# Casting the projection weights of the stick-breaking heads on GpSimd instead of VectorE

## The diff under test

The tiles in question are those whose cast falls beside the stick-breaking heads, from tile 7 on, 22 in all. They are cast by GpSimd, which counts them on a semaphore of its own; TensorE and the loads wait on the one of the two semaphores that belongs to the tile.

```diff
+        sb_casts = [w_index(it) + 2 for g in range(NSB) for it in plan.tensor[g]
+                    if it[0] != "z" and it[1] in "kqv" and it[-1] == 0 and it[2] == 0 and w_index(it) >= 5]
+        cast_no, pool_cast_no = {}, {}
         for j in range(3, NW):
-            if not direct(j):
+            if j in sb_casts:
+                pool_cast_no[j] = len(pool_cast_no) + 1
+            elif not direct(j):
                 cast_no[j] = len(cast_no) + 1
...
+        def cast_done(e, j):
+
+            if j in pool_cast_no:
+                e.wait_ge(s_castp, pool_cast_no[j])
+            else:
+                e.wait_ge(s_cast, cast_no[j])
+
         def w_ready(e, j):
...
-                e.wait_ge(s_cast, cast_count(j))
+                cast_done(e, j)
...
                 for u in used_by([it]):
-                    if w_index(u) + 2 < NA:
+                    if w_index(u) + 2 < NA and w_index(u) + 2 not in pool_cast_no:
                         vector_cast(e, w_index(u) + 2)
...
         def pool_load(e, j):
-            e.wait_ge(s_cast, cast_count(j - 2))
+            cast_done(e, j - 2)
             w_load(e, j, s_wa[(j - 3) % 2], 16)
+
+        def pool_cast(e, j):
+            w_arrived(e, j)
+            w_freed(e, j - 4)
+            e.tensor_copy(out=flat(bf_tile(j)), in_=flat(stage(j))).then_inc(s_castp, 1)
...
                 for u in used_by([it]):
+                    if w_index(u) + 2 in pool_cast_no:
+                        pool_cast(e, w_index(u) + 2)
                     if w_index(u) + 4 < NA:
                         pool_load(e, w_index(u) + 4)
```

More of the change, by code:

```diff
@@ L382, in flat, with w_index @@
             return t[:, :, :].rearrange("p a b -> p (a b)")
+        def w_index(it):
+            if it[1] == "g":
+                return 3 * HX + it[2]
+            return 3 * it[0] + "kqv".index(it[1])
         def uTs(k, a, b):
@@ L485, in build_nc @@
                 ring_in[j] = 16 * ring_loads[ring_n(j)]
-        cast_no = {}
+        sb_casts = [w_index(it) + 2 for g in range(NSB) for it in plan.tensor[g]
+                    if it[0] != "z" and it[1] in "kqv" and it[-1] == 0 and it[2] == 0 and w_index(it) >= 5]
+        cast_no, pool_cast_no = {}, {}
         for j in range(3, NW):
-            if not direct(j):
+            if j in sb_casts:
+                pool_cast_no[j] = len(pool_cast_no) + 1
+            elif not direct(j):
                 cast_no[j] = len(cast_no) + 1
@@ L519, in build_nc @@
         s_wc = sems("w_in_back", 3)
-        s_cast0, s_cast, s_used = sem("cast_front"), sem("cast_done"), sem("w_used")
+        s_cast0, s_cast, s_castp, s_used = sem("cast_front"), sem("cast_done"), sem("cast_pool"), sem("w_used")
         s_warm, s_stat, s_u, s_tp, s_ua, s_ud, s_wfb = (sem(n) for n in (
@@ L626, in used_by @@
             return [it for it in its if it[1] in "kqvg" and it[-1] == 0 and (it[1] == "g" and it[3] == 0 or it[1] != "g" and it[2] == 0)]
[L628 to L631, removed]
         def mix_order(hf):
```

## The computation

```python
proj = u @ w_in            # u: [2048, 2048] a core; q, k, v of 16 heads x 128, forget logits, gates
# branch A, stick-breaking, strictly causal
z = einsum("bhqd,bhkd->bhqk", q_blk, k) * HEAD_DIM ** -0.5
log_keep = where(mask, log_sigmoid(-z), 0.0)
between = cumsum(log_keep, axis=3, reverse=True) - log_keep
w = where(mask, exp(log_sigmoid(z) + between), 0.0)
o_sb = einsum("bhqk,bhkd->bhqd", w, v)
# branch B: softmax attention with a cumulative forget bias
merged = sigmoid(g_sb) * (o_sb @ w_branch_sb) + sigmoid(g_fx) * (o_fx @ w_branch_fox)
mix = merged @ w_out
```

## Baseline

| | before |
|---|---|
| median time | 3643.84 us (3 runs, 3634.45 to 4133.37) |
| profiled execution | 3629.15 us |
| its span, slowest core | 3627.6 us |
| busy over the span | TensorE 3479.1 us (96%), VectorE 2316.0 (64%), ScalarE 1470.3 (41%), GpSimd 334.2 (9%) |
| scans of the stick-breaking rows | 128, from 111.7 to 599.9 us, 309.9 us busy |
| chain of waits, 110 to 606 us | scan 39.6%, TensorE's q and k projections 13.8%, VectorE's product with the scan 8.1%, DMA to the transposed tile 8.0% |

### Its profile

How to read it: one execution, slowest core, us unless ns; L and a number is a source line. 1 busy time by engine, 2 the same in 40 slices (tenths; PEclk the granted TensorE clock), 3 DMA queues, 4 the chain that set the end, 5 groups by cost and what they waited for, 6 DMA issues and landing times.

```text
span 3627.6 us, 59622 instructions; the slowest of 8 cores (3606.2 to 3627.6 us)
## 1 busy us (share of the span) xinstructions
PE 3479.1 (96%) x19904; PEld 1748.7 (48%) x20244; DVE 2316.0 (64%) x2396; ACT 1470.3 (41%) x2299; POOL 334.2 (9%) x467
## 2 busy tenths in 40 slices
PE   6999999999989999997999999999999999999999
PEld 6556555656644444443444444444444444444444
DVE  5788889777865544344445888875433777776343
ACT  5676767777871111222213454442111333333001
POOL 1000000000011111211221000000000000000001
PEclk9999999999999999998999999999999999999999
DMA  8466565777779958997887767755875677765688
GB/s 261 125 147 141 132 133 137 164 155 152 171 193 279 285 196 260 303 300 245 267 256 211 235 247 260 248 192 163 221 236 170 228 226 225 241 191 162 173 289 278
DMA packets 479544, 770.74 MB, mean 212 GB/s; under 512 B 337280, under 2 KB 357376, under 8 KB 437904
## 3 DMA queue, kind: packets, MB, share of 16 engines
q1 hardware_dynamic: 437200, 546.62, 53.9%
q0 software_dynamic: 40896, 216.10, 17.6%
q10 hardware_dynamic: 1152, 4.19, 0.3%
HBM read 585.07 MB, written 102.04 MB: 189 GB/s over the span
## 4 chain that ended last, share of the span: by engine, by line
PE 69%; DMA 12%; DVE 11%; issue 5%; ACT 2%; SPq 0%; DVEq 0%; POOL 0%; ACTq 0%; POOLq 0%
PE ps L993 23%; PE ps L932 10%; PE ps L1033 7%; PE ps L840 7%; PE ps L901 7%; DVE Pr L1505 5%; PE ps L874 4%; DMA wsh<-wfu_t 3%; PE ps L835 3%; PE ps L804 2%; DMA WT<-W 2%; PE ps L1046 2%; DMA wst<-wfd_t 2%; PE ps L782 2%; DMA xb<-x 2%
## 5 line engine op out<-in xcount | busy, mean ns | idle before, releaser
L993 PE MATMUL ps<-u2T,comb 128*128 128x512 bf16 x2758 | 620.6, 380 | 11.7 <-ACT junk L1266 8.6
L1732 DVE TENSOR_TENSOR comb<-wsh,wsh 128x1024 bf16<-128x1024 f32 x440 | 520.1, 1217 | 84.4 <-DMA wsh<-wfg_t 34.0
L840 PE MATMUL ps<-uT,wbf 128*128 128x512 bf16 x2053 | 492.3, 381 | 8.5 <-ACT sg L1128 3.1
L993 PE MATMUL ps<-ysum,comb 128*128 128x512 bf16 x2071 | 471.2, 380 | 15.7 <-DVE ps L1748 13.5
L993 PEld LDWEIGHTS ps<-u2T,comb 128*128 128x128 bf16 x2816 | 276.0, 98 | 342.6 <-issue 11.8
L1426 DVE CAST wbf<-wst 128x2048 bf16<-128x2048 f32 x206 | 260.0, 1271 | 276.7 <-DMA wst<-wg_t 94.4
L901 PE MATMUL ps<-uT,wbf 128*128 128x512 bf16 x1819 | 405.9, 381 | 22.8 <-ACT sg L1224 20.9
L1505 DVE TENSOR_TENSOR_SCAN Pr<-kp 128x2047 bf16<-128x2047 f32 (+15 forms) x128 | 309.9, 2421 | 39.8 <-ACT kp L1156 31.2
L993 PEld LDWEIGHTS ps<-ysum,comb 128*128 128x128 bf16 x2112 | 206.3, 98 | 266.7 <-issue 22.2
L840 PEld LDWEIGHTS ps<-uT,wbf 128*128 128x128 bf16 x2112 | 201.5, 98 | 231.0 <-issue 11.1
L901 PEld LDWEIGHTS ps<-uT,wbf 128*128 128x128 bf16 x1856 | 182.2, 98 | 242.7 <-issue 26.3
(11 more groups left out here) (154 smaller groups left out, 3918.8 us busy)
## 6 DMA issues: line engine op xcount, KB each, us to landing
wsh<-wfg_t SPq DMA_DIRECT2D x176, 512.0 KB, 7.0
wsh<-wfu_t SPq DMA_DIRECT2D x176, 512.0 KB, 7.5
wst<-wfd_t SPq DMA_DIRECT2D x66, 1024.0 KB, 8.7
wst<-wg_t SPq DMA_DIRECT2D x56, 1024.0 KB, 11.9
wst<-wqkv_t POOLq DMA_DIRECT2D x42, 1024.0 KB, 6.1
wbf<-Bs SPq DMA_DIRECT2D x70, 512.0 KB, 4.3
wst<-wo_t SPq DMA_DIRECT2D x32, 1024.0 KB, 8.4
wst<-wb_t SPq DMA_DIRECT2D x30, 1024.0 KB, 11.3
```

The costliest lines, as they stand in the source:

```text
L840: ins = e.matmul(out=bt, lhsT=w[:, k, :], rhs=uTs(k, tc * 512, (tc + 1) * 512), start=(k == 0), stop=(k == KC - 1))
L993: ins = e.matmul(out=banks[bank], lhsT=w[:, k, :], rhs=YS[t][:, k, :], start=(t in (M5, M4) and k == 0), stop=(k == 7), skip_group_check=True)
L1732: e.tensor_tensor(out=flat(comb_tile(hf, q)), in0=flat(a), in1=flat(b), op=op).then_inc(s_cd, 1)
```

## A guess before measuring

VectorE and TensorE, both near full from 110 to 606 us, bound the heads: 18 us of casts off the path, capped by TensorE at 14, half taken, so 8 less than 3643.84 gives 3636 us, range 3618 to 3656.

## Measured

New time over old: 1.0156, so slower.

The change makes the kernel slower by 1.6%: 1.0156 times the kernel before, 95% interval 1.0113 to 1.0199. A second measurement of the same code gave 1.0138 (1.0095 to 1.0181). Some executions of either kernel run with a whole die at a lower granted clock, and all times and ratios here are of the others (so not the plain median of the changed kernel, 3966.56 us of 4, which holds two such executions): 3691.84 and 3692.13 us after, against 3634.45 to 3643.84 us before.

What follows compares the result with a forecast made beforehand.

Steps and rivals of the forecast that it cites:

- VectorE's casts stand in line with the scans: Stick-breaking heads: 22 casts of 1.219 us delay next scans; about two thirds count, at most 18 us off the path.
- likely 7 to 8: Stick-breaking heads: TensorE's idle time caps the gain at about 14 us; half of that is taken.
- GpSimd has the time: Beside the heads: GpSimd casts a tile in 1.9 to 3.8 us, one tile (about 20 us) ahead of its use.
- the half already given up: Half of the 14 us cap, left out for turns between engines; stretched casts or products subtract nothing more.
- The strongest way to the other side: Heads: GpSimd casts hold VectorE their whole length, 22 x (3.8 - 1.2) = 57 us more, about 3700 us, still within 2%.
- The slack of about 20 us: Beside the heads: each tile is cast one tile ahead of its use, about 20 us.

## Review

### Why the prediction was wrong

Main cause. The forecast was 3636 us, 8 us less than before; measured was a loss of 1.4 to 1.6%, about 50 us. It arises within the stick-breaking heads, whose last scan starts at 656.4 us and not at 599.9, and it has two parts. First, VectorE got no time back: a GpSimd cast and a scan or product held each other up, and VectorE's scans and products became 40.6 us longer for the 26.8 us of casts that left it. Second, the engines wait longer: GpSimd issues a load of weights behind each cast, so with the casts the loads moved too, and the transposing DMAs beside them land late (in the fourth to eighth heads the one of the third-longest row after 7.4 to 9.4 us, once 13.9, in place of 3.4 to 3.7). In a later head (heads four to seven, mean of the eight cores) the time went from 60.9 to 68.0 us; of these 7.1 us, 1.6 are VectorE's busy time and 5.1 its idle time before scans. When GpSimd was made to wait for VectorE's rows, as the kernel before does, the loss fell from 1.4 to 0.9%; with casts of 16 of the 2048 columns the same wait took it from 2.1 to 0.3%.

The start of the last scan in six kernels, on the slowest core traced and as the median of the eight cores (of cores 0 to 3 in the third row):

| what runs beside the heads | last scan | median | ratio to before |
|---|---|---|---|
| full casts on VectorE (before) | 599.9 us | 599.7 us | 1 |
| 16-column casts on VectorE | 589.1 us | 591.4 us | 1.0002 |
| 16-column casts on GpSimd, held to VectorE's rows | 612.8 us | 607.8 us | 1.0030 |
| full casts on GpSimd, held to VectorE's rows | 634.0 us | 631.8 us | 1.0094 |
| full casts on GpSimd, free (the change) | 656.4 us | 650.2 us | 1.0138, 1.0156 |
| 16-column casts on GpSimd, free | 664.6 us | 660.2 us | 1.0212 |

Within one trace the cores differ by 9 to 27 us, so steps of a few us mean nothing. The medians give 16 us for moving tiny casts and the loads behind them, 24 us more for casting in full, and 18 us more for letting GpSimd run free. But the parts don't simply add: with GpSimd free, casting in full makes the stage 10 us shorter and not 24 us longer, since it also moves the loads. That both parts cost time is shown by these runs; how much of the 50 us belongs to each is not.

Point by point:

- *VectorE's casts stand in line with the scans, and at most 18 us, likely 7 to 8, come off.* The mechanism and the size were right for this stage: with the casts left on VectorE and cut to 16 columns, the stage ended 10.8 us earlier on the cores traced, 8.3 us by the medians. What failed is the step from the stage to the end. That kernel took 1.0002 (0.9985 to 1.0018) of the time before: the gain to be had at the end was zero within the interval. At the first store of the mixer's output 4.7 us of the lead were left by the medians, at the last 4.1.

- *GpSimd has the time, and some stretching needs no more than the half already given up.* This step failed. The sum gave 7 to 8 us back and set nothing against them; in its place VectorE was busy for 19.5 us more in the whole kernel. GpSimd's idle time says nothing, since here its casts didn't run beside a scan. A 16-column cast recorded 0.15 us behind a scan's start took 3.46 us and ended with it; a full cast recorded 0.06 us behind a scan's start made the scan 5.46 us long and not 3.62. In each head three VectorE instructions grew by 4.3 us in sum, more than the 3.7 us of the casts that left. The trace of the kernel before showed it already. The prediction took GpSimd's cast as 1.9 to 3.8 us; the one of 3.80 us met a VectorE instruction and outlasted it by 1.76 us, and the next, of 1.89 us, began first and made the same kind of VectorE instruction 3.91 us long in place of 2.35:

```profile
19.79 2.35 DVE L1434 SCALAR_TENSOR_TENSOR ut<-xs,rs,g 128x2048 bf16<-128x2048 f32 x1 [4.12 <-ACT rs L1075]
20.10 3.80 POOL L1845 CAST wbf<-wst 128x2048 bf16<-128x2048 f32 x1 [19.40 <-DMA wst<-wqkv_t]
...
26.45 1.89 POOL L1845 CAST wbf<-wst 128x2048 bf16<-128x2048 f32 x1 [2.55 <-DMA wst<-wqkv_t]
26.57 3.91 DVE L1434 SCALAR_TENSOR_TENSOR ut<-xs,rs,g 128x2048 bf16<-128x2048 f32 x1 [2.59 <-ACT rs L1075]
```

  The slack of about 20 us that the prediction gave a tile is too small (a tile is cast two tiles, some 40 us, ahead of its use), but nothing hung on it. The Trainium skill, in "Trainium Architecture — The Big Picture", section "What this means for kernel authors", calls the pair of ports that VectorE and GpSimd share an exclusive lock and no split of bandwidth; "GPSIMD Engine Reference", section "1. Specifications", names VectorE instructions with two SBUF inputs among those that contend. The traces agree with both: the scan and the product have two SBUF inputs each, and whole instructions waited for each other.

- *The strongest way to the other side: the casts hold VectorE for their whole length, 57 us more, about 3700 us.* The total came near that, but in part for another reason, so this is luck. VectorE was busy for 19.5 us more and not 57, as a cast that left saved 1.22 us and made the instruction beside it 1.1 to 1.8 us longer; the rest is waiting. And with every tile cast twice on GpSimd the total stayed the same (1.0136 against 1.0138).

- *What the prediction left out: the loads behind the casts.* It took a tile that is ready in time to be a tile that costs nothing, and had no term for the loads. TensorE did always have its tiles: no wait of it for a cast stands in the traces of these heads. But a load of 1 MB goes out when its cast ends. Before, it followed the transpose of the row by 1.6 us, and that transpose landed in 3.4 us. In the changed kernel it left 0.5 us ahead (411.33 and 411.8 us), and the transpose took:

```profile
L2100 SPq DMA_TRANSPOSE WT<-W x1: 2298/2298/2298, 411.8 to 411.8; - x1
...
DMA to landing us min/median/max: 7.6/7.6/7.6
```

- Among the longest rows this can be borne, since ScalarE needs the tile back only four rows later. At the end of a head rows take 2 us or less, and the third load goes out at 450.22 us, in the middle of them, where before it went out beside the last row. The transpose issued at 450.1 lands after 6.3 us, and this follows (timeline of the changed kernel):

```profile
456.43 1.02 ACT L1171 ACTIVATE W<-ps 128x1024 bf16<-128x1024 f32 x1 [2.99 <-DMA WT<-W]
457.57 0.13 PEld L793 LDWEIGHTS ps<-kT,qT 128*128 128x128 bf16 x2 [3.94 <-issue]
457.60 0.54 PE L793 MATMUL ps<-kT,qT 128*128 128x512 bf16 x2 [3.47 <-ACT W L1171]
...
459.03 4.42 DVE L1516 TENSOR_TENSOR_SCAN Pr<-kp 128x2047 bf16<-128x2047 f32 x1 [5.32 <-ACT kp L1167]
```

ScalarE waits 3.0 us, TensorE 3.5 and VectorE 5.3. Before, VectorE waited 1.9 us on average for the first scan of a head, so some 3.5 us of what this head got longer are in this one wait: from one second-longest scan to the next a head took 60.2 us (366.00 to 426.21), and takes 67.5 (399.58 to 467.03). TensorE pays once more after such a gap. Busy time and clock of the changed kernel just behind it (TensorE, weight loads, VectorE, ScalarE, GpSimd, granted clock, DMA share, GB/s):

```profile
457.60:461.60 4.00, 3.62 (x12) 1.46 (x13) 2.57 (x1) 3.79 (x5) 0.00 (x0) 0.62 0.00 0
```

In the gap itself the granted clock was still 1.00 (454.0 to 457.6 us, TensorE busy 0.13 us of it). A mean of 0.62 lies between the two levels, 1.2 GHz for most of it and 2.4 GHz for the rest. The Trainium skill says in "TensorE: Matmul & The Clock Gate", section "What's actually happening", that idling brings the lower level and activity the higher one; the trace agrees. Over the stage the granted clock was 0.95, and 0.99 before.

That the moment of the loads matters was shown by the runs that held them back; that it is their order against the transposes within about 1 us, and not some wider timing, is read from the traces and wasn't isolated. Two things speak against the order alone. With 16-column casts on VectorE a load that left 0.5 us behind a transpose still made it land in 6.3 us, and the stage was not longer for it. And with GpSimd held to VectorE's rows the transposes just behind a load landed later still (8.7 us with 16-column casts, up to 10.3 with full ones), while the stage was shorter than with GpSimd free. Which of the moved loads costs how much stays open: holding back one cast in three, so that the pair of loads breaks up, brought the kernel from 1.4 to 1.1%.

### What to carry to other kernels

An instruction that issues a transfer when it ends is also the clock of that transfer. Before moving it to another engine, list what it releases, and check which small transfers with little slack the large one will now leave ahead of. Before counting on GpSimd as a spare engine, look at what VectorE runs in those moments: beside long scans and products of two SBUF operands it had no time to give here. A cast that takes twice its usual time in the trace you start from (3.80 and 1.89 us here) is a sign to look there. And before paying for a gain in one stage, test whether it reaches the end: 8 us gained in this stage left nothing in the total (1.0002), while 8 us lost in it, with 16-column casts on GpSimd held to VectorE's rows, left 0.3%.

### What the runs showed of the hardware

- A GpSimd cast and a VectorE scan or product held each other up for whole instructions: a 16-column GpSimd cast beside a scan took 3.46 us and ended with it, one beside nothing 0.20 us, and a full one alone 1.90 us where VectorE's takes 1.22. A full cast that had to wait ended 1.69 to 1.76 us behind the VectorE instruction.
- Which of the two goes first can't be read from the recorded starts. A cast 0.15 us behind a scan's start waited for the scan, one 0.06 us behind it went first, and one 0.39 us behind the start of a product of 512 columns (0.43 us by itself) also took its usual 1.90 us, and the product ended after 2.58 us.
- A transposing DMA took longer where a plain load of 1 MB left just ahead of it. That of a head's third-longest row (1792 columns), fourth to eighth heads, eight cores: 3.4 to 3.7 us when the load left 1.6 us behind it (before), 7.4 to 9.4 us and once 13.9 when the load left 0.5 us ahead (the change), 11.1 to 25.6 us between two loads 1.3 to 1.7 us apart (16-column casts on GpSimd, free). Short rows' transposes 0.3 us behind a load took 5.1 to 6.9 us (before, slowest core).
- In the second head the same transpose took 18.9 to 26.1 us on the eight cores of the changed kernel, and 3.4 to 5.8 before. No run shows why so much more than in the later heads.
- A gap of 3.5 us on TensorE was followed by 4 us at a mean granted clock of 0.62, after 1.00 in the gap.
